# Seven chunks of a convolution block's first projection as three rounded products, with the weights' low parts made by accumulating transfers

## What was changed

Chunk 0 stays as it was. For chunks 1 to 7 each half (value or gate) has one of four pairs of buffers, in turn. ScalarE writes the rounded weights (`conf_hi`) and their negative (`conf_lo`); a transfer from GpSimd's queue, SBUF to SBUF, adds the float32 weights, 128 x 1024 elements (512 KB), to the negative, which leaves the low part. TensorE waits for this and makes three products for each of the eight blocks of the inner dimension. The input is split too: ScalarE rounds it, VectorE subtracts.

```diff
@@ buffers @@
+        conf_x, conf_x_hi, conf_x_lo = aT[:, :, 0:T], view(aT_r, 0, KT, 2 * T)[:, :, T:2 * T], view(arena_r, 7168, KT, T)
+        conf_hi = [x[:, 0:D] for x in (z_r, o_r, rowbc_r, decay_r)]
+        conf_lo = [arena_r[:, at:at + D] for at in (9216, 10240, 11264, 4352)]
+        def conf_turn(c, half):
+            return divmod(2 * (c - 1) + half, 4)
@@ TensorE, glu_pair(c) @@
-                feature_block(use, slot(c0 + c)[:, 0:D], lambda k: aT[:, k, 0:T], fresh=() if c else (3,))
-                filled(feature_block(use, slot(c0 + c)[:, D:2 * D], lambda k: aT[:, k, 0:T], T), use)
+                if c == 0:
+                    feature_block(use, slot(c0 + c)[:, 0:D], lambda k: aT[:, k, 0:T], fresh=(3,))
+                    filled(feature_block(use, slot(c0 + c)[:, D:2 * D], lambda k: aT[:, k, 0:T], T), use)
+                    return
+                pe.wait_ge(conf_x_split, 4)
+                for half in range(2):
+                    turn, b = conf_turn(c, half)
+                    pe.wait_ge(conf_w_lo[b], 16 * (turn + 1))
+                    out_cols = bank(use)[:, half * T:half * T + T]
+                    for k in range(KT):
+                        at = slice(k * P, k * P + P)
+                        mm(out_cols, conf_hi[b][:, at], conf_x_hi[:, k, :], start=(k == 0), stop=False)
+                        mm(out_cols, conf_lo[b][:, at], conf_x_hi[:, k, :], start=False, stop=False)
+                        last = mm(out_cols, conf_hi[b][:, at], conf_x_lo[:, k, :], start=False, stop=(k == KT - 1))
+                    if half:
+                        filled(last, use)
+                    else:
+                        last.then_inc(conf_half, 1)
@@ ScalarE @@
+            def conf_round(c, half):
+                n = FIRST["conf_i"] + c
+                turn, b = conf_turn(c, half)
+                act.wait_ge(ring_ready[SLOT_OF[n]], 16 * (TURN_OF[n] + 1))
+                if turn and half:
+                    wait_full(act, USE["conf_i"][c - 2])
+                elif turn:
+                    act.wait_ge(conf_half, c - 2)
+                raw = out_weights(n, half)
+                fn(conf_hi[b], raw, ACT.Copy)
+                fn(conf_lo[b], raw, ACT.Copy, scale=-1.0).then_inc(conf_neg, 1)
+            conf_round(1, 0)
             act.wait_ge(mod_ready, 3)
             norm_evac(3)
+            for kp in range(4):
+                pair = slice(2 * kp, 2 * kp + 2)
+                wait_read(act, USE["norm3"][kp])
+                fn(conf_x_hi[:, pair, :], conf_x[:, pair, :], ACT.Copy).then_inc(conf_x_rounded, 1)
+            conf_round(1, 1)
+            conf_round(2, 0)
...
             for c in range(7):
                 glu_gate(c)
+                if c == 0:
+                    conf_round(2, 1)
+                else:
+                    for half in range(2):
+                        if 2 + c < KT:
+                            conf_round(2 + c, half)
@@ VectorE, after norm_evac(3) @@
+            for kp in range(4):
+                pair = slice(2 * kp, 2 * kp + 2)
+                dve.wait_ge(conf_x_rounded, kp + 1)
+                tt(conf_x_lo[:, pair, :], conf_x[:, pair, :], conf_x_hi[:, pair, :].bitcast(F32),
+                   ALU.subtract).then_inc(conf_x_split, 1)
@@ GpSimd @@
-            for n, c in enumerate(CONV_PE):
+            def conf_low(c, half):
+                turn, b = conf_turn(c, half)
+                pool.wait_ge(conf_neg, 2 * (c - 1) + half + 1)
+                raw = out_weights(FIRST["conf_i"] + c, half)
+                gp.dma_start(conf_lo[b], raw, accum_op=ALU.add).then_inc(conf_w_lo[b], 16)
+            def taps_of(n):
+                c = CONV_PE[n]
...
+            conf_low(1, 0)
+            for n in range(2):
+                taps_of(n)
             for use in USE["norm3"]:
                 wait_full(pool, use)
...
+            conf_low(1, 1)
+            conf_low(2, 0)
+            for n in range(2, len(CONV_PE)):
+                taps_of(n)
+            conf_low(2, 1)
+            for c in range(3, KT):
+                for half in range(2):
+                    conf_low(c, half)
```

More of the change, by code:

```diff
@@ L619, in build @@
         csig_ready, conv31, csq_ready, csq_done = sem("csig_ready"), sem("conv31"), sem("csq_ready"), sem("csq_done")
+        conf_x_rounded, conf_x_split = sem("conf_x_rounded"), sem("conf_x_split")
+        conf_neg, conf_half = sem("conf_neg"), sem("conf_half")
+        conf_w_lo = [sem(f"conf_w_lo{b}") for b in range(4)]
         ln_sd, ln_x, conf_out = sem("ln_sd"), sem("ln_x"), sem("conf_out")
```

## The program it belongs to

```python
def conformer_conv(h, w_in, b_in, dw_w, dw_b, ln_g, ln_b, w_out, b_out):
    val, gate = jnp.split(h @ w_in + b_in, 2, axis=-1)      # (256,1024) @ (1024,2048)
    u = val * jax.nn.sigmoid(gate)
    u = depthwise_conv_centred(u, dw_w) + dw_b              # 31 taps
    u = jax.nn.silu(layer_norm(u, ln_g, ln_b))
    return u @ w_out + b_out
```

## Where the time went without the edit

| | us |
|---|---|
| median of 3 runs | 1325.77 (1323.71 to 1328.1) |
| profiled execution, its time | 1321.74 |
| its span | 1319.9 |
| TensorE busy | 1250.8 (95%) |
| VectorE busy | 908.4 (69%) |
| ScalarE busy | 542.6 (41%) |
| GpSimd busy | 125.2 (9%) |
| 16 DMA engines' share in the chunks, 525.5 to 560 us | 0.45 to 0.47 |

### Its profile

The page is one execution under the profiler, slowest core; times in us unless marked ns, Lnnn a source line. Parts: engine busy times, 40 slices in busy tenths (PEclk is TensorE's granted clock), DMA queues, the critical chain, the costliest instruction groups (busy, mean ns, idle before and its releaser), DMA issues. The chain is left out here.

```text
span 1319.9 us, 19518 instructions
## 1 busy us (share of the span) xinstructions
PE 1250.8 (95%) x7382; PEld 996.3 (75%) x7382; DVE 908.4 (69%) x1554; ACT 542.6 (41%) x906; POOL 125.2 (9%) x165
## 2 busy tenths in 40 slices
PE   4999979999999998999999999899999999899997
PEld 1777646557888887884688888777878987788886
DVE  0547896458777775795777777389977545777776
ACT  2664266345444444015543334311226534544443
POOL 0062022000000002000000000245530000000000
PEclk8999989999999998999999999899999999999999
DMA  9322377995655542421455555124333433555551
GB/s 390 138 81 96 136 288 287 365 344 185 238 184 184 186 158 72 157 97 47 164 220 191 191 191 191 65 96 150 138 105 136 144 112 128 192 191 184 184 182 54
DMA packets 24951, 225.80 MB, mean 171 GB/s; under 512 B 2738, under 2 KB 2866, under 8 KB 4659
## 3 DMA queue, kind: packets, MB, share of 16 engines
q1 hardware_dynamic: 23328, 220.31, 45.7%
q10 hardware_dynamic: 1554, 4.56, 1.0%
HBM read 223.81 MB, written 1.05 MB: 170 GB/s over the span
## 5 line engine op out<-in xcount | busy, mean ns | idle before, releaser
L955 PE MATMUL psum<-aT_r,arena_r 128*128 128x512 f32 x920 | 327.5, 398 | 1.4 <-DVE arena_r L2363 1.0
L2363 DVE TENSOR_TENSOR arena_r<-ring,arena_r 128x1024 fp32r<-128x1024 f32 x188 | 220.4, 1221 | 98.2 <-ACT arena_r L1700 98.1
L956 PE MATMUL psum<-aT_r,arena_r 128*128 128x256 f32 x920 | 258.1, 281 | 0.0
L1700 ACT ACTIVATE arena_r<-ring 128x1024 fp32r<-128x1024 f32 x188 | 186.9, 1051 | 143.6 <-PE psum L990 133.3
L990 PE MATMUL psum<-arena_r 128*128 128x512 f32 x876 | 213.4, 392 | 0.0
L832 PE MATMUL psum<-aT,ring 128*128 128x256 f32 (+1 forms) x896 | 211.0, 394 | 0.0
L955 PEld LDWEIGHTS psum<-aT_r,arena_r 128*128 128x128 f32 x920 | 172.8, 188 | 43.9 <-issue 2.0
L832 PEld LDWEIGHTS psum<-aT,ring 128*128 128x128 f32 x896 | 170.2, 192 | 38.9 <-issue 17.5
L990 PEld LDWEIGHTS psum<-arena_r 128*128 128x128 f32 x876 | 159.5, 188 | 34.8
L956 PEld LDWEIGHTS psum<-aT_r,arena_r 128*128 128x128 f32 x920 | 173.7, 189 | 2.6
L1712 ACT ACTIVATE nrm<-nrm 128x256 f32<-128x256 f32 x76 | 31.8, 418 | 165.1 <-DVE nrm L2381 161.9
(11 more groups left out here) (550 smaller groups left out, 1900.8 us busy)
## 6 DMA issues: line engine op xcount, KB each, us to landing
ring<-in_w_ffn SPq DMA_DIRECT2D x44, 1536.0 KB, 6.7
ring<-in_w_mod SPq DMA_DIRECT2D x32, 1536.0 KB, 8.6
ring<-in_w_ff SPq DMA_DIRECT2D x32, 1024.0 KB, 4.8
ring<-in_w_in_g SPq DMA_DIRECT2D x8, 1536.0 KB, 6.5
ring<-in_w_conf_i SPq DMA_DIRECT2D x8, 1024.0 KB, 5.0
ring<-in_w_hyb_f SPq DMA_DIRECT2D x4, 1536.0 KB, 6.8
ring<-in_w_in_a SPq DMA_DIRECT2D x4, 1536.0 KB, 6.6
ring<-in_w_in_b SPq DMA_DIRECT2D x4, 1536.0 KB, 6.3
```

The costliest lines, as they stand in the source:

```text
L955: mm(bank(use).rearrange("p (a t) -> p a t", a=2), hi, x_both[:, :, k, :], start=(k == 0), stop=False)
L956: last = mm(bank(use)[:, T:2 * T], lo, x_hi[:, k, :], start=False, stop=(k == KT - 1))
L1700: fn(out_hi[2] if last_out else w_hi[j % 2][:, at], slot(c)[:, at], ACT.Copy).then_inc(split_hi, 1)
L2363: tt(lo, slot(c)[:, at], hi.bitcast(F32), ALU.subtract).then_inc(split_ready, 1)
```

## Measured

The kernel now needs 0.71% more time.

The kernel became slower: 1334.01 us median of 10 runs (1327.78 to 1339.48) against 1324.99 us of 10 runs of the kernel before (1322.96 to 1328.1), a ratio of 1.0071, 95% interval [1.0053, 1.009]. The profiled execution has a span of 1329.2 us, 9.3 us more than before, and that is about the distance by which the layer norm's sums now start later (607.63 against 598.31 us). Behind them the two traces run alike (721.6 us to the end of the span in both).

A forecast was written before the change was run, and what follows sets the result against it. TensorE was taken to bound the stage. Seven chunks' products could save 9 to 10 us, but with low-part transfers at 5.5 us the stage gains about 2.5 us: 1323 us predicted, range 1314 to 1337.

The forecast's parts named there:

- Who sets the end: Projection stage: TensorE ends it with the layer norm's sums at 598.31 us; VectorE's convolution ends about 4 us earlier.
- What the products save: TensorE's projection chunks: 48 rounded products each, falling from about 7 to about 5.4 us; seven save 9 to 10 us.
- When the low parts come: Low-part chain: two chunks cost about 8 us plus the transfer, against 13.8; break-even 5.7 us, full gain 2.8 us.
- the 2.5 us of gain: Projection stage: what it was to gain in all if each accumulating transfer took 5.5 us.
- The price of one transfer alone: Accumulating 512 KB transfer: plain 3.5 us by interpolation, 5.0 us if reading the destination doubles the part growing with size.
- The strongest way to the other side: Projection chunks: accumulating transfers take 9 us, TensorE waits at every chunk, kernel about 1335 us; slower had 0.30.
- The rival, a late start: Follow-up's theory, no chance given: buffer-to-products chain too long; earlier rounding gains 2.5 to 3 us in three turns each.

## Review

### Why the prediction was wrong

The prediction was 1323 us, range 1314 to 1337, with 0.38 for faster by over 0.3% and 0.30 for slower. Measured was 1334.01 us, ratio 1.0071. The range held it; the direction was the other one.

**The main cause.** The accumulating transfers, beside the weight loads, fill the DMA engines, land in 8.3 us (median) instead of the 5.5 us that was assumed, and TensorE waits for them: 12.7 us in six waits. With a plain copy in place of the accumulation (which leaves out the low part) and all else equal, the transfers landed in 3.6 us and the kernel took 1317.79 us; with the accumulation kept and the weight loads beside it cut to a sixteenth of their bytes, they landed in 5.1 us and it took 1319.61 us. Either brings the kernel from 9 us above the one before to 5 to 7 us below.

**Who sets the end: right.** TensorE was to set the end of the stage, with VectorE's taps only a few us earlier. So it is after: the taps end at 603.95 us and the layer norm's sums start at 607.63 us, 9.3 us later than before, and the span is 9.3 us longer.

**What the products save: right in kind, a little too high.** A chunk was to fall from about 7 to 5.4 us, and seven to save 9 to 10 us. Measured were 0.120 us per product and 5.8 us per chunk, against 6.9 us; seven save 8 us.

**When the low parts come: the step that failed.** The chain was given as: a buffer comes free, then sigmoid and two copies (2.6 us), one transfer, a chunk's products; two chunks cost about 8 us plus the transfer, against 13.8 us before, so the break-even was a transfer of 5.7 us. What failed is the size of the transfer: it was put at 5.5 us, with "Sharing the engines with the weight loads adds some" for the loads beside it, and measured 8.3 us (median). In chunks 4 and 6 the chain closed through the gate half, which the prediction didn't follow by itself, with transfers of 9.7 and 8.9 us. The gate half's transfer starts two copies later and has only half a chunk of products behind it, so the 8 us stand, but it lands behind its chunk's first transfer. Chunk 2 ends at about 543.1 us, the gate half of chunk 4 is issued at 547.87 and lands 9.7 us later, and chunk 4 ends at about 561.9: 18.8 us for two chunks. The next two took 16.7 us.

The 8 us with the median of 8.3 us give a loss of 2.5 us per two chunks, some 9 us over seven, and the loss was 9 us. That it fits so closely is partly luck: 3.4 us of the loss are the lower clock, which this sum leaves out. Nor do the 2.5 us of gain follow from the chain: 5.5 us is 0.2 us below its break-even, under 1 us over seven chunks.

The price of one transfer alone was nearly right: 5.0 us by interpolation from plain transfers with the growing part doubled, and 4.7 us measured where nothing ran beside it. What wasn't worked out is the sum over the engines. Per chunk two transfers need 2 x 2.73 = 5.5 us of all 16 engines and one weight load 2.99 us, together 8.4 us; a chunk's products take 5.8 us. Chunks 1 to 6 in fact took 53.0 us, 8.8 us each, with the engines busy at a share of 0.97. The rows of the kernel before were enough to see it coming: a share of 0.45 in chunks of 6.9 us is 3.1 us per chunk for the loads, and two transfers with a growing part of 1.5 us doubled are 6.1 us more, an estimate of 9.2 us. A landing time that holds for one transfer in idle engines was used where the engines were full.

The Trainium skill (DMA: Bandwidth & Descriptors, "Anatomy of one DMA — SWDGE (gpsimd) path") fits a transfer issued from GpSimd as 2.0 us plus its bytes over 436 KB per us, an estimate of 3.2 us for 512 KB. The plain copies, at 3.6 us, come near it; the accumulating transfers, at 4.7 us alone and 8.3 us beside the weight loads, lie well above it.

**What wasn't in the account.** Behind waits TensorE ran at the lower of its two clocks, 1.2 GHz, in three runs of 12 to 14 products: 0.213 us apart in place of 0.120, mean granted clock 0.84 to 0.87 in the three chunks with waits, about 3.4 us in all. It went where the waits went: with the plain copy and with the small loads, where 3.3 and 2.6 us of waits were left, the granted clock from 528 to 575 us was 1.00.

**The strongest way to the other side: it happened, nearly as told.** The prediction named a transfer of 9 us, two in flight beside the loads, TensorE waiting at every chunk, and about 1335 us; measured were 8.3 us, waits at chunks 2, 4 and 6 alone, and 1334.01 us. The lower clock, which it didn't name, made up a part. With 0.30 it had less weight than the sum over the engines would have given it.

**The rival, a late start.** With the value half's rounding put ahead of the previous sigmoid the transfers started earlier, the time fell to 1329.07 us, and TensorE's waits from 12.7 to 7.6 us; but the transfers then landed in 9.3 us, at a DMA share of 1.03. So the order on ScalarE is a part of the loss, and the full engines remain.

### What to carry to other kernels

Before work is moved to the DMA engines, add up their time in the stage, per turn: what the loads use already (share times length) plus every new transfer, with an accumulating one at nearly twice the engine time of a copy (2.73 against 1.49 us here), and compare it with the turn of the engine that is to be fed. The landing time of one transfer in idle engines is no guide once that sum nears the turn: here it was 4.7 us alone, 5.1 us (median) at a share of 0.76 and 8.3 us at 0.96. Where a buffer's turn is a chain over several engines, put the link that starts the slow one ahead of work that can wait, as rounding ahead of the sigmoid did here (4.9 us).

### What the runs showed of the hardware that wasn't expected

An accumulating transfer from SBUF to SBUF, 128 x 1024 float32, took 2.73 us of all 16 DMA engines, a plain copy of the same shape from the same queue 1.49 us; alone the first landed in 4.7 us. The weight loads beside it made it land later but didn't raise its engine time: with them cut to a sixteenth it was 2.79 us.

VectorE's taps (two operands in SBUF) are held up by GpSimd's subtractions. With the low parts made by GpSimd's subtraction, fourteen taps took 10.48 us beside two of them and 16.80 us beside five instead of 6.37, and the kernel 1338.39 us, more than with the transfers. Two operations with one operand from SBUF, ahead of the taps, took 4.67 us instead of 0.73. The Trainium skill (SBUF — State Buffer, "Who interferes with whom") says that a VectorE instruction with two inputs from SBUF contends with a GpSimd instruction that reads SBUF; the taps of this trace agree. The same section of the Trainium skill says that DMA does not contend with a compute engine, and the transfers indeed left the taps as they were: 0.473 to 0.487 us each in the changed kernel.
